# Recurrence and merge as one stage on split inputs, with the gate products first and the weights' low parts on VectorE

## The reference, cut to what the change touches

The whole program is two transformer-like blocks in f32 on x of 1024 tokens and 1024 channels. The change touches the first block, namely the gated linear recurrence (four heads, chunks of 32 tokens, two directions) and the merge of its output with the attention's.

## Time and profile before

| | before |
|---|---|
| measured, median of three | 3507.95 us |
| the profiled execution's own time | 3508.18 us |
| span of the profile | 3506.1 us |
| TensorE busy | 3262.6 us (93%) |
| VectorE busy | 1879.7 us (54%) |
| ScalarE busy | 1203.9 us (34%) |
| GpSimd busy | 653.3 us (19%) |
| mean granted TensorE clock | 0.953 |

### The profile page before, as it was taken

One profiled execution on the slowest core, in us unless ns is written; L12 is line 12 of the kernel. 1 busy time (PEld: TensorE's weight loads), 2 busy tenths in 40 slices (PEclk: granted clock), 3 DMA queues, 4 the chain that ended last, 5 costly groups with the idle time before them and its releaser, 6 DMA issues. The chain is left out here.

```text
span 3506.1 us, 38398 instructions
## 1 busy us (share of the span) xinstructions
PE 3262.6 (93%) x15060; PEld 2438.4 (70%) x15060; DVE 1879.7 (54%) x2863; ACT 1203.9 (34%) x1878; POOL 653.3 (19%) x616
## 2 busy tenths in 40 slices
PE   7999999998999999999998988987888899999997
PEld 4476554545787878888886866664466678888785
DVE  6546645555233464444476544354765485565558
ACT  3325622223322343333234232542220253333444
POOL 2100000000100045453001010010000025454442
PEclk7999999996999999999999999998989899999998
DMA  5430000001333122224774132233324132232865
GB/s 224 181 132 13 10 25 25 25 1 55 138 97 144 69 85 81 85 87 154 265 297 150 44 100 64 82 116 124 103 72 156 48 114 97 100 113 95 273 228 171
DMA packets 124763, 389.24 MB, mean 111 GB/s; under 512 B 15751, under 2 KB 33159, under 8 KB 109352
## 3 DMA queue, kind: packets, MB, share of 16 engines
q1 hardware_dynamic: 86872, 267.32, 21.9%
q0 software_dynamic: 21056, 111.05, 8.5%
q10 hardware_dynamic: 16656, 8.42, 1.3%
HBM read 312.17 MB, written 74.58 MB: 110 GB/s over the span
## 5 line engine op out<-in xcount | busy, mean ns | idle before, releaser
L1620 PE MATMUL banks<-work,weight_ring 128*128 128x512 f32 (+1 forms) x640 | 265.0, 560 | 5.4 <-ACT x L1710 4.9
L2224 POOL TENSOR_TENSOR quad_raw<-quad_raw 128x512 f32<-128x512 f32 x160 | 233.6, 1461 | 125.1 <-DMA quad_raw<-in_w_gu 118.9
L2356 PE MATMUL banks<-block_t_high,quad_low 128*128 128x512 f32 x608 | 236.6, 389 | 0.0
L1620 PEld LDWEIGHTS banks<-work,weight_ring 128*128 128x128 f32 x640 | 115.9, 190 | 115.0 <-issue 104.5
L2509 ACT ACTIVATE quad_partial<-banks 128x512 f32<-128x512 f32 x160 | 95.6, 598 | 247.0 <-PE banks L2356 236.6
L1820 DVE SCALAR_TENSOR_TENSOR x<-x,work,banks 128x128 f32<-128x128 f32 x320 | 111.3, 348 | 128.3 <-PE banks L1656 119.8
L2354 PE MATMUL banks<-block_t_high,quad_high_b 128*128 128x512 f32 x456 | 177.5, 389 | 0.1
L2355 PE MATMUL banks<-block_t_low,quad_high_b 128*128 128x512 f32 x456 | 177.4, 389 | 0.0
L2356 PE MATMUL banks<-block_b_high,quad_low 128*128 128x512 f32 x456 | 177.4, 389 | 0.0
L3370 PE MATMUL banks<-mix_high,ring_parts 128*128 128x512 f32 x320 | 135.7, 424 | 13.3 <-ACT work L3429 4.4
L2595 DVE TENSOR_TENSOR quad_gated<-banks,quad_partial 128x512 f32<-128x512 f32 x40 | 27.7, 691 | 217.8 <-PE banks L2356 211.2
(11 more groups left out here) (650 smaller groups left out, 8068.1 us busy)
## 6 DMA issues: line engine op xcount, KB each, us to landing
quad_raw<-in_w_gu SPq DMA_DIRECT2D x40, 768.0 KB, 4.2
condition_space<-in_mod_w POOLq DMA_DIRECT2D x24, 1024.0 KB, 7.0
pair_raw<-in_w_down SPq DMA_DIRECT2D x22, 1024.0 KB, 5.1
down_raw<-in_w_down SPq DMA_DIRECT2D x33, 512.0 KB, 4.5
columns_raw<-ffn_blocks SPq DMA_DIRECT2D x33, 512.0 KB, 5.7
weight_ring<-in_w_merge SPq DMA_DIRECT2D x24, 512.0 KB, 3.6
quad_raw<-in_w_gu SPq DMA_DIRECT2D x48, 256.0 KB, 3.0
weight_ring<-in_dft SPq DMA_DIRECT2D x12, 1024.0 KB, 5.1
```

Of the source, the lines that this page charges most:

```text
L1620: mm = e.matmul(pg.ps[:, bank_of(h, n), 0:b - a], slot[:, (2 * k + t) * P:(2 * k + t + 1) * P], h1[:, k, a:b], start=(k == 0), stop=(k == ...
L2224: e.tensor_tensor(self.weight(n, out), self.weight(n, a), self.weight(n, b), op).then_inc(self.sums.sem, 1)
L2356: mm = e.matmul(bank, w_lo[:, k], hi[:, k], start=False, stop=(k == 3), skip_group_check=again)
```

```diff
         self.ring_raw = [self.big[:, at:at + T] for at in RING_AT]
-        self.y_low, self.y_high = self.rounded("y_low", M_YAT)(KT, T), self.rounded("y_high", M_W1)(KT, T)
-        self.h1_low, self.h1_high = self.rounded("h1_low", M_H, KT * TA)(KT, TA), self.rounded("h1_high", M_X)(KT, T)
+        self.y_low, self.y_high = self.rounded("y_low", M_X)(KT, T), self.rounded("y_high", M_YAT + T)(KT, T)
+        self.h1_low = self.rounded("h1_low", M_H, KT * TA)(KT, TA)
+        high = self.rounded("h1_high_first", M_YHG, 3 * TA)(3, TA), self.rounded("h1_high_rest", M_V, 5 * TA)(5, TA)
+        self.h1_high = [high[0][:, k, :] if k < 3 else high[1][:, k - 3, :] for k in range(KT)]
         self._v = self._a = None
         self.shared, self.shared_dram = {}, {}
...
+class MergeRing:
...
+    HGRN, GATES, ALL = 4 * 4, 4 * 4 + 2 * KT, 4 * 4 + 3 * KT
+
+    def __init__(self, pg, f0):
+        self.pg, self.f0 = pg, f0
+        self.loaded = [pg.shared_sem(f"projection_loaded_{n}", 16 * len(range((n + 1) % 3, self.ALL, 3))) for n in range(3)]
+        self.high, self.split, self.full, self.read = (pg.shared_sem(f"projection_{n}", c) for n, c in (
+            ("high", self.ALL), ("split", self.ALL), ("full", 8 * KT), ("read", 8 * KT)))
...
+    def used(self, e, i):
+
+        if i < self.HGRN:
+            h, t = divmod(i, 4)
+            e.wait_ge(self.pg.ps_full, self.f0 + 10 * h + (3, 6, 8, 10)[t])
+        elif i < self.GATES:
+            self.full.wait(e, 2 * (i - self.HGRN) + 2)
+        else:
+            self.full.wait(e, 4 * KT + 4 * (i - self.GATES) + 4)
...
+    def load(self, e):
+
+        for i in range(self.ALL):
+            if i >= 3:
+                self.used(e, i - 3)
+            e.dma_start(self.pg.ring_raw[self.slot(i)], self.source(i)).then_inc(self.loaded[self.slot(i)].sem, 16)
+
+    def take_high(self, e, i):
+
+        self.loaded[self.slot(i)].wait(e, 16 * (i // 3 + 1))
+        e.activation(self.pg.ring_high[self.slot(i)], self.pg.ring_raw[self.slot(i)], ACT.Copy).then_inc(self.high.sem, 1)
+
+    def take_low(self, e, i):
+
+        at = self.slot(i)
+        self.high.wait(e, i + 1)
+        e.tensor_tensor(self.pg.ring_low[at], self.pg.ring_raw[at], self.pg.ring_high[at].bitcast(F32),
+                        ALU.subtract).then_inc(self.split.sem, 1)
...
+class MergeGates:
+    IN_LOOP, IN_HEAD = 5, 8
...
+    def product(self, e, p, k):
+
+        pg, (i, s) = self.pg, divmod(p, 2)
+        if k == 0:
+            self.ring.split.wait(e, self.ring.HGRN + i + 1)
+        w_hi, w_lo = (v[:, k * P:(k + 1) * P] for v in self.ring.parts(self.ring.HGRN + i))
+        a, b = LAT[s]
+        bank = pg.ps[:, self.bank(p), :]
+        e.matmul(bank, w_hi, pg.h1_high[k][:, a:b], start=(k == 0), stop=False)
+        e.matmul(bank, w_hi, pg.h1_low[:, k, a:b], start=False, stop=False)
+        mm = e.matmul(bank, w_lo, pg.h1_high[k][:, a:b], start=False, stop=(k == KT - 1))
+        if k == KT - 1:
+            mm.then_inc(self.ring.full.sem, 1)
+
+    def sigmoid(self, e, p):
+
+        self.ring.full.wait(e, p + 1)
+        if p >= 2:
+            self.stored[p % 2].wait(e, 16 * (p // 2))
+        e.activation(self.staging[:, p % 2, :], self.pg.ps[:, self.bank(p), :], ACT.Sigmoid).then_inc(self.ring.read.sem, 1)
+
+    def store(self, e, p):
+
+        i, s = divmod(p, 2)
+        n, g = divmod(i, 2)
+        self.ring.read.wait(e, p + 1)
+        e.dma_start(self.dram[n, :, g, s * HALF:(s + 1) * HALF], self.staging[:, p % 2, :]).then_inc(self.stored[p % 2].sem, 16)
...
+        def first_gates():
+            for k in range(KT):
+                e.wait_ge(h_split, k + 1)
+                for n in range(FG):
+                    product(0, n, k)
+
+        def merge_gate(p, ks):
+
+            for k in ks:
+                if k == 0:
+                    if p == 0:
+                        e.wait_ge(pg.ps_free, f0 + FH * (HEADS - 1) + FG + 2)
+                    elif p == 6:
+                        e.wait_ge(sm_rd, 16 * HEADS)
+                    else:
+                        ring.read.wait(e, p if p < 6 else p - 1)
+                mg.product(e, p, k)
 
...
                 if h + 1 < HEADS:
                     project(h + 1, beside[s])
+                else:
+                    merge_gate(s // 4, range(2 * (s % 4), 2 * (s % 4) + 2))
             if h + 1 < HEADS:
                 project(h + 1, all_of([FG + 1]))
+            else:
+                merge_gate(5, range(4, KT))
+                for p in (6, 7):
+                    merge_gate(p, range(KT))
             turn_outputs(h)
...
-        project(0, all_of(range(FH)))
+        first_gates()
+        project(0, all_of(range(FG, FH)))
...
+        ring.take_high(e, 0)
+        input_high(0)
+        ring.take_high(e, 1)
+        for k in range(1, KT):
+            if k == 3:
+                e.wait_ge(pg.v_kept, 64)
+            input_high(k)
+        ring.take_high(e, 2)
+        if f0:
+            e.wait_ge(pg.ps_free, f0)
         store(0, range(FG))
+        ring.take_high(e, 3)
         gate_logs(0)
         for h in range(HEADS):
+            ring.take_high(e, 4 * h + 4)
...
             store(h, range(FG, FH))
+            weights = {5: 4 * h + 5, 10: 4 * h + 6, 15: 4 * h + 7}
+            if h + 1 == HEADS:
+                weights[19] = 4 * h + 8
...
                 if h + 1 < HEADS:
                     store(h + 1, [n for n in range(FG) if finished[n] == s - 1])
+                elif s and s % 4 == 0:
+                    mg.sigmoid(e, s // 4 - 1)
+                if s in weights:
+                    ring.take_high(e, weights[s])
...
+        ring.take_low(e, 0)
+        input_low(0)
+        ring.take_low(e, 1)
+        for k in range(1, KT):
+            input_low(k)
+        ring.take_low(e, 2)
...
                 ch(e.tensor_scalar(a[d], a[d], -1.0, 1.0, ALU.mult, ALU.add))
+            ring.take_low(e, 4 * h + 4)
...
+                if s in weights:
+                    ring.take_low(e, weights[s])
...
     def tensor(e):
+        for p in range(mg.IN_HEAD, GA):
+            if p == 9:
+                read.wait(e, 7)
+            elif p == 11:
+                read.wait(e, 8)
+            elif p >= 12:
+                read.wait(e, p - 3)
+            for k in range(KT):
+                mg.product(e, p, k)
+        e.wait_ge(pg.hgrn_done, 4)
+        for n in range(KT):
+            i = ring.GATES + n
             split.wait(e, i + 1)
+            w_hi, w_lo = ring.parts(i)
+            for q in range(4):
+                br, s = 1 - q // 2, q % 2
+                p = GA + 4 * n + q
+                read.wait(e, p - 7)
                 bank = pg.ps[:, p % 8, :]
+                for k in range(4):
+                    j = 4 * (1 - br) + k
+                    if n == 0 and s == 0:
+                        y_split.wait(e, j + 1)
+                    at = slice((4 * br + k) * P, (4 * br + k + 1) * P)
+                    e.matmul(bank, w_hi[:, at], pg.y_high[:, j, half(s)], start=(k == 0), stop=False)
+                    e.matmul(bank, w_hi[:, at], pg.y_low[:, j, half(s)], start=False, stop=False)
+                    mm = e.matmul(bank, w_lo[:, at], pg.y_high[:, j, half(s)], start=False, stop=(k == 3))
                 mm.then_inc(full.sem, 1)
...
+        read.wait(e, GA)
+        for n in range(KT):
+            e.wait_ge(gates[n % 2], 16 * (n // 2 + 1))
+            a, b = ([sg[:, n % 2, 2 * s + g, :] for s in range(2)] for g in range(2))
             for s in range(2):
+                p = GA + 4 * n + s
+                full.wait(e, p + 1)
+                if n >= 2:
+                    e.wait_ge(mix_split, 2 * (n - 2) + s + 1)
+                e.tensor_tensor(a[s], pg.ps[:, p % 8, :], B[:, n % 2, 0, half(s)], ALU.mult).then_inc(read.sem, 1)
+            if n:
+                for s in range(2):
                     low(n - 1, s)
+                if ring.GATES + n + 2 < ring.ALL:
+                    ring.take_low(e, ring.GATES + n + 2)
+            for s in range(2):
+                p = GA + 4 * n + 2 + s
+                full.wait(e, p + 1)
+                st = 2 * n + s
+                if n >= 2:
+                    e.wait_ge(summed, 2 * (n - 2) + s + 1)
+                ins = e.tensor_tensor(b[s], pg.ps[:, p % 8, :], B[:, n % 2, 1, half(s)], ALU.mult)
+                ins.then_inc(read.sem, 1)
+                read.wait(e, p + 1)
+                e.tensor_tensor(a[s], a[s], b[s], ALU.add).then_inc(summed, 1)
...
-    pg.stage(name="merge", sync=sync, gpsimd=pool, tensor=tensor, scalar=scalar, vector=vector)
+    pg.stage(name="merge", gpsimd=pool, tensor=tensor, scalar=scalar, vector=vector)
+    pg.together("hgrn_merge", 2)
```

More of the change, by code:

```diff
@@ L1476, in vector @@
                 e.tensor_scalar(S[:, i % 4, 0:640], S[:, i % 4, 0:640], ri[:, i:i + 1], None, ALU.mult).then_inc(pr, 1)
-    core_at = pg.at()
+    pg.core_at = core_at = pg.at()
     def gpsimd(e):
         e.wait_ge(pg.stage_done, 3 * core_at)
```

(170 more changed lines are left out.)

121 lines of the change are left out of this document (54 added, 67 removed).

## The result

The kernel takes 3447.76 us with the change (median of four runs, 3446.19 to 3448.62) against 3507.24 us before: a ratio of 0.984, with an interval of 0.9827 to 0.9853. That is 59.5 us less. A repetition gave 3446.6 us beside 3504.19 us, a ratio of 0.9831 (0.9817 to 0.9844).

A forecast was written before the change was run, and what follows sets the result against it. TensorE was taken to set the pace in the first three heads and the merge, waiting on the recurrence in the fourth head; 5 + 3 + 44 + 1 = 53 us off 3508 gave 3455 us, 3436 to 3478 with 8 in 10.

The forecast's parts named there:

- products of 256 columns: Projections: 64 split products, three 0.19 us loads outlasting their streams, about 0.6 us against 0.44, 10 us lost.
- Fourth head and merge: From 774.3 to about 1115 us: gate products beside the recurrence, TensorE's own work 294 us, 3 us of waits, saves 44 us.
- 1 us at the tail: End of the merge: branch products used straight from the banks shorten the tail by 1 us.
- Between the heads: Three changes of head: VectorE's chain doesn't shrink; no gain, 1 us more each, TensorE waits 5 to 7 us.
- Clock loss after these waits: First three heads: a possible clock dip with TensorE's waits at changes of head, 5 us taken off the gain.
- 256 products of 512 columns: Projections: split product 0.68 us against 0.88 us in f32, saving some 46 us, not all of it arriving.
- First projections: Ahead of the first head: 3 us saved, since splitting the inputs delays the start of the projections.
- the first three heads: Heads one to three: 10 us saved over the three, less 5 for clock.
- the low parts fit VectorE's gaps within the steps: Inside the recurrence's steps: the low parts fit into VectorE's gaps; no separate size given.
- The feared outcome: Heads: extra VectorE and ScalarE operations break the recurrence's pace, TensorE held at half clock, 3530 us; chance 0.05 slower.

## Why the prediction was right, and which of its terms were not

The forecast was 3455 us, 53 us less than before; measured were 3447.76 us, 59.5 us less. The main cause of the gain is twofold. Eight gate products of the merge now run beside the fourth head's recurrence, where TensorE had been waiting at half clock: with those products put back behind the head alone, the kernel took 3475.22 us, 0.9923 of the kernel before run beside it (the change as it stands: 0.984, and 0.9831 in a repetition), and the stretch from the start of that head to the output projection 333.9 instead of 305.7 us. And three products on split values need less of TensorE than one in f32: with single f32 products in the recurrence's projections alone the kernel took 3475.12 us, a ratio of 0.9918, and the part of the trace from the end of attention to the output projection was 24.2 us longer. With both undone it took 3502.56 us, 0.9994 (0.9984 to 1.0004) of the kernel before, so these two carry nearly all of it. The whole came out 6.5 us larger than forecast, most likely since the products of 256 columns, counted as a loss, are a gain.

- **Fourth head and merge, forecast 44 us and 1 us at the tail, measured 43.7 together.** The reasoning was that TensorE's own work, 294 us, would be the length of this stretch but for 3 us of waits. It holds: from the head's first transpose to the merge's last matmul it is 300.3 us instead of 342.7, 42.4 less, with TensorE busy 297.0 and idle 3.3; from there to the output projection 5.4 instead of 6.7 us, 1.3 less. The term joined two things. 28.2 us come from the overlap: 9.6 us of waits, and 18.6 us for which TensorE was busy longer with as many matmuls at a clock of 0.90 instead of 0.99. 15.5 us come from the rest of the change there, mostly shorter waits (TensorE idle 24.6 us before, 12.9 with the gate products behind the head); that kernel still has them (349.4 before, 333.9 us). It also shows the half clock again, 0.52 in the head.
- **Between the heads, forecast no gain, 1 us more and a wait of 5 to 7 us.** It holds. From the last matmul of a head's steps to the next head's first transpose TensorE took 25.0 us before and 25.95 after, it waits 5.7 us of it, and VectorE's chain ends just as the head starts. With single f32 products it is 25.9 us as well, so the cheaper products gain nothing here. With the 1.22 us low part moved from VectorE to GpSimd, VectorE's first scan there grew from 2.82 to 5.00 us and the time from the transposed outputs to the next head by 1.1 us: what lengthens this chain delays the next head.
- **Clock loss after these waits, forecast 5 us.** It holds in kind and size. The granted clock is 0.50, of the two levels the 1.2 GHz one, in the first 3.8 us of the second head after the 5.7 us wait. With the wait filled by 22 matmuls that nobody needs it stays at 1.00, 2.4 GHz, and the second and third heads take 89.3 us each instead of 93.1 and 91.2: 5.6 us for those two. The loss is not the same in every trace: with the gate products behind the fourth head, and the same wait, it is 3.7 us.
- **Products of 256 columns, forecast a loss of 10 us: wrong.** The step that failed was that three weight loads of 0.19 us would outlast their streams, so that such a split product (three matmuls in place of one in f32) would take 0.6 us. The trace of the changed kernel shows loads and matmuls of 256 columns starting 0.115 us apart (below): 0.35 us a product against 0.43 in f32, where the two instructions start 0.215 us apart. The 64 of them need about 5 us less of TensorE, where a loss of 10 was counted. (For the 256 products of 512 columns the forecast's own 0.88 and 0.68 us give 51 us saved and not its 46; the traces show 0.86 and 0.68 us, 45 us.)

Timeline of TensorE in the first projections, after (start us, us):

```profile
454.45 0.19 PEld L1743 LDWEIGHTS banks<-h_high_rest,ring_parts 128*128 128x128 f32 x1
454.68 0.28 PE L1743 MATMUL banks<-h_high_rest,ring_parts 128*128 128x256 f32 x1
454.68 0.19 PEld L1744 LDWEIGHTS banks<-h_low,ring_parts 128*128 128x128 f32 x1
454.79 0.28 PE L1744 MATMUL banks<-h_low,ring_parts 128*128 128x256 f32 x1
454.79 0.19 PEld L1745 LDWEIGHTS banks<-h_high_rest,ring_parts 128*128 128x128 f32 x1
454.91 0.28 PE L1745 MATMUL banks<-h_high_rest,ring_parts 128*128 128x256 f32 x1
454.91 0.19 PEld L1743 LDWEIGHTS banks<-h_high_rest,ring_parts 128*128 128x128 f32 x1
455.03 0.40 PE L1743 MATMUL banks<-h_high_rest,ring_parts 128*128 128x512 f32 x1
```

The 0.19 us is the recorded duration of one load, not how far apart two may start: the load at 454.79 starts 0.11 us after the one before it, whose record ends later. The Trainium skill, "TensorE: Matmul & The Clock Gate", section "LDWEIGHTS (loading the stationary operand)", puts a load of 128 columns at 128 / 1.2 = 107 ns; the recorded duration here is 188 ns, and the distance of 0.11 us between starts fits the page's figure better than the duration does. Whether the load or the stream sets this distance is not shown: with the columns doubled to 512 it doubles too, to 0.23 us.

- **First projections, forecast 3 us, measured 6.1 (4.7 in the repetition), and the first three heads, forecast 10 less 5 for the clock, measured 12.0 (10.4).** Both were sized too small, by some 3 (2) and 7 (5) us. In the first projections the split products save 11.6 us (68.0 us with single f32 products, 56.4 with split ones) and the splitting of the inputs costs 5.5 (62.5 us before); TensorE waits 4.5 us there for the first low part of the inputs. In the heads, with the waits filled and the clock kept, 5.9 us a head are gained (95.2 to 89.3), 17.6 over three where 10 were counted. The 256-column products are the likely reason: 16 stand in the first projections and 16 beside each of the first three heads, and 16 products at 0.35 instead of 0.6 us make 4 us. That is more than the 3 and 7.6 us missing, so something else took a little back, and no run changed these products alone.
- **That the low parts fit VectorE's gaps within the steps: nothing speaks against it.** VectorE is busy 59.0 us in the first head instead of 54.3, and the head still falls from 95.2 to 89.4 us. The feared outcome, the recurrence out of step and half clock through the heads, did not come: the clock of the first three heads is 0.94 to 0.99.

What stays open: with both gains undone, the new order, the missing stage change and the splitting overhead together show as 7 us gained in the trace and as 1.6 us, not told from zero, in the times.

## What to carry to other kernels

A product beside a stage that waits on another engine is worth the waits that it fills and the clock that it keeps, and not its own length: here 28.2 us, 9.6 of waits and 18.6 by the clock, for eight products that cost 43. A cheaper product is worth nothing where another engine's chain covers it (25.9 us between two heads with either kind), and the new pause can cost clock besides; count savings place by place, not by the number of products. For pitch, read the distance between starts, since a record's duration says nothing of how closely the next may follow.

## What the hardware showed that was not expected

- Weight loads recorded at 0.19 us overlap each other: matmuls of 256 columns, each with a load of its own, start 0.115 us apart, those of 512 columns 0.23 us apart.
- A VectorE scan with two operands in SBUF took 5.00 us instead of 2.82 while GpSimd ran a subtraction, also on SBUF, recorded at 2.47 us; the 2.18 us more are nearly all of that operation. The Trainium skill, "SBUF — State Buffer", section "SBUF: two separate sides", says that the two engines share one pair of ports as an exclusive lock, taken also by a VectorE operation with two SBUF inputs against a GpSimd one that reads SBUF, so that "the other fully blocks". The trace agrees: 2.82 us of work, and 2.18 us more while GpSimd's 2.47 us ran.
- The dip of the clock after the same 5.7 us wait of TensorE between two heads is not always equally long: in the changed kernel the second head shows 0.78 for the 6 us after its first 4, while with the gate products behind the fourth head the second head was at 1.00 by then and took 90.8 instead of 93.1 us. It also comes without such a wait: with the waits filled, the first head, which has none ahead of it, shows 0.79 from its fourth to its tenth microsecond, when TensorE was busy 4.4 of 6 us, and takes 90.8 us; in the changed kernel the same head, busy for the same 4.4 us but at 1.00, takes 89.4 us.
